# Differential heads of a decoder layer: probabilities times x first, then times the value weights

## What was changed

The differential heads form U = A x first (8 blocks of 128 dimensions, fp32, moving width 256 for the four heads together), scaled by the norm's gain on the way out of PSUM, and then U W, with the raw fp32 weights and two heads side by side. The projection of the differential values, with its splits of units 8 and 9 of before, is gone; the factor of each key's RMS norm goes into A. MoBA's values are projected first, into the slots' order given below. The mask is added on VectorE in the instruction that takes the maximum; it writes the masked scores to SBUF, where the exponential reads them. MoBA's probabilities are scaled on VectorE and turned by plain transposes; MoBA's product with V runs as pairs of 64x64 outputs. The output projection takes MoBA's half first.

```diff
-V_UNITS = ((8, 9), (10, 13))
-O_UNITS = (11, 12, 14, 15)
-SPLIT = (0, 1, 2, 3, 8, 9, 10, 13)
+V_UNITS = ((10, 11), (8, 9))
+O_UNITS = (14, 15, 12, 13)
+DIFF_V, MOBA_V = V_UNITS
+SPLIT = (0, 1, 2, 3, 8, 9)
...
-EXTRA_RAW = {"kn": 7, "sq": 9, "kt1": 10, "h0": 10, "h2": 10, "h1": 13, "h3": 13, "hi0": 13, "hi1": 13,
-             "v0": 13, "v1": 13, "kt0": 13}
+EXTRA_RAW = {"kn": 7, "sq": 8.5, "h1": 9, "h3": 9, "hi0": 9, "hi1": 9, "kt1": 9.3, "v0": 9.6, "v1": 9.6,
+             "h0": 11, "kt0": 11.5, "h2": 11.5}
...
+            def times_x(d):
+                act.wait_ge(u_done, d + 1)
+                nc.scalar.activation(UT[:, d], ps[:, V_BANK + d % 4, d // 4 * GROUP:(d // 4 + 1) * GROUP]
+                                     .rearrange("p (n q) -> p n q", q=OWN), ACT.Copy, scale=VEC[:, d:d + 1]).then_inc(u_ev, 1)
...
             def exps(p):
 
                 act.wait_ge(nb_s, p + 1)
-                if p >= 2:
-                    act.wait_ge(pt_s, p - 1)
-                nc.scalar.activation(PR[:, p % 2], ps[:, Q_BANK + p % 2], ACT.Exp, bias=NB[:, p:p + 1],
+                nc.scalar.activation(PR[:, p % 2], PR[:, p % 2], ACT.Exp, bias=NB[:, p:p + 1], scale=-1.0,
                                      accum_out=SUM[:, p:p + 1]).then_inc(ex_s, 1)
...
             def maxima(p):
 
                 dve.wait_ge(sc_s, p + 1)
-                nc.vector.tensor_reduce(NB[:, p:p + 1], ps[:, Q_BANK + p % 2], AX.X, ALU.max, negate=True).then_inc(nb_s, 1)
+                if p >= 2:
+                    dve.wait_ge(pt_s, p - 1)
+                nc.vector.tensor_tensor_reduce(PR[:, p % 2], ps[:, Q_BANK + p % 2], maskB, -1.0, LARGEST, ALU.add, ALU.min,
+                                               NB[:, p:p + 1]).then_inc(nb_s, 1)
 
             def turner(p):
 
@@ -639,13 +643,20 @@
                     dve.wait_ge(lam_s, 1)
                 r = RS[:, p:p + 1]
                 step(nc.vector.reciprocal(r, SUM[:, p:p + 1]))
-                if p >= 2:
-                    dve.wait_ge(pt_s, p - 1)
                 if p < DIFFS:
-                    ins = nc.vector.tensor_scalar(TURN[:, p % 2, 0:OWN], map_sum, r, LAMV, ALU.mult, ALU.mult)
+                    if p >= 2:
+                        dve.wait_ge(pt_s, p - 1)
+                    ins = nc.vector.tensor_scalar(TURN[:, p % 2], map_sum, r, LAMV, ALU.mult, ALU.mult)
                 else:
-                    ins = nc.vector.tensor_scalar(TURN[:, p % 2], ident, r, None, ALU.mult)
+                    ins = nc.vector.tensor_scalar(PR[:, p % 2], PR[:, p % 2], r, None, ALU.mult)
                 ins.then_inc(tn_s, 1)
...
+            def diff_by_key(p):
+
+                dve.wait_ge(pt_s, p + 1)
+                nc.vector.tensor_tensor(AT[:, :, p],
+                                        ps[:, PROB_BANK + p % 2, 0:TT * OWN].rearrange("p (k q) -> p k q", q=OWN),
+                                        RX.unsqueeze(2).broadcast_to([P, TT, OWN]), ALU.mult).then_inc(at_ev, 1)
...
+            k_rows(1, 2)
+            k_rows(1, 3)
             maxima(0)
             maxima(1)
-            k_rows(1, 2)
             turner(0)
             turner(1)
-            split_lo(10)
-            k_rows(1, 3)
+            diff_by_key(0)
             maxima(2)
+            diff_by_key(1)
             maxima(3)
-            k_norm(1)
             turner(2)
             turner(3)
-            split_lo(13)
+            k_norm(1)
+            diff_by_key(2)
+            diff_by_key(3)
             maxima(4)
             maxima(5)
             turner(4)
             turner(5)
-
-            dve.wait_ge(os_s, 1)
-            step(nc.vector.tensor_reduce(SO[0:OWN], OS[:], AX.X, ALU.add))
-            step(rsqrt(RO[0:OWN], SO[0:OWN], 1.0 / P, slice(0, OWN), DIFFS))
-            nc.vector.tensor_tensor(ON[:], ps[0:OWN, DIFF_BANK].rearrange("p (n d) -> p n d", d=P),
-                                    RO[0:OWN].unsqueeze(2).broadcast_to([OWN, DIFFS, P]), ALU.mult).then_inc(on_s, 1)
             maxima(6)
             turner(6)
             maxima(7)
             turner(7)
-            dve.wait_ge(pv_s, 1)
-            moba = ps[:, PROB_BANK].rearrange("p (n a q) -> p n a q", a=2, q=OWN)
-            nc.vector.tensor_copy(MIX[HEAD:P, DIFFS:PAIRS], moba[HEAD:P, :, 1]).then_inc(mv_s, 1)
+
+            dve.wait_ge(os_s, 1)
+            step(nc.vector.tensor_reduce(SO[:, 0:2], OS[:], AX.X, ALU.add))
+            step(rsqrt(RO[:, 0:2], SO[:, 0:2], 1.0 / P, slice(0, P), 2))
+            nc.vector.tensor_tensor(ON[:], ps[:, DIFF_BANK, 0:2 * P].rearrange("p (n d) -> p n d", d=P),
+                                    RO[:, 0:2].unsqueeze(2).broadcast_to([P, 2, P]), ALU.mult).then_inc(on_s, 1)
...
-                    pe.wait_ge(ex_s, p - 1)
-                bank = ps[:, Q_BANK + p % 2]
-                nc.tensor.matmul(bank, QB[:, p].rearrange("p a q -> p (a q)"), KTR[:, p], start=True, stop=False,
-                                 skip_group_check=True)
-                nc.tensor.matmul(bank, identB, maskB, start=False, stop=True,
-                                 skip_group_check=True).then_inc(sc_s, 1)
+                nc.tensor.matmul(ps[:, Q_BANK + p % 2], QB[:, p].rearrange("p a q -> p (a q)"), KTR[:, p], start=True,
+                                 stop=True, skip_group_check=True).then_inc(sc_s, 1)
...
-                cols = OWN if p < DIFFS else P
                 for kt in range(TT):
-                    ins = nc.tensor.matmul(ps[:, bank, kt * cols:(kt + 1) * cols], PR[:, p % 2, kt * P:(kt + 1) * P],
-                                           TURN[:, p % 2, 0:cols], start=True, stop=True, skip_group_check=True)
+                    of_keys = PR[:, p % 2, kt * P:(kt + 1) * P]
+                    if p < DIFFS:
+                        ins = nc.tensor.matmul(ps[:, bank, kt * OWN:(kt + 1) * OWN], of_keys, TURN[:, p % 2],
+                                               start=True, stop=True, skip_group_check=True)
+                    else:
+                        ins = nc.tensor.transpose(ps[:, bank, kt * P:(kt + 1) * P], of_keys, ident)
...
                 if tt == 1:
                     pe.wait_ge(kt_ev, 2)
                     turn_k(0, 2)
                     turn_k(0, 3)
...
+                if tt == 3:
                     pe.wait_ge(qn_s, 1)
                     for n in range(4):
                         ins = nc.tensor.transpose(ps[:, Q_BANK, n * P:(n + 1) * P], Q[:, n * P:(n + 1) * P], ident)
                     ins.then_inc(qt_s, 1)
...
+
+            def in_v_b(tt):
+                if tt == 0:
                     pe.wait_ge(qb_s, 2)
                     scores(0)
                     scores(1)
...
+                if tt == 1:
                     turn_p(0)
                     scores(2)
                     turn_p(1)
                     scores(3)
...
+                if tt == 3:
                     turn_p(2)
                     turn_p(3)
...
+
+            kv_unit(MOBA_V[0], 0, V_BANK, None, in_v_a)
+            kv_unit(MOBA_V[1], 1, V_BANK, v_done, in_v_b)
+
+            pe.wait_ge(kn_s, 2 * TT)
+            pe.wait_ge(at_ev, DIFFS)
+            pe.wait_ge(nb_s, DIFFS)
+            for n in range(4):
+                turn_k(1, n)
+
+            def probs_times_x(d):
+
+                if d < 4:
+                    pe.wait_ge(v_ev, d + 1)
+                else:
+                    pe.wait_ge(u_ev, d - 3)
+                bank = ps[:, V_BANK + d % 4, d // 4 * GROUP:(d // 4 + 1) * GROUP]
+                for kt in range(TT):
+                    ins = nc.tensor.matmul(bank, XTOK[:, kt, d * P:(d + 1) * P], AT[:, kt].rearrange("p n q -> p (n q)"),
+                                           start=kt == 0, stop=kt == TT - 1, skip_group_check=True)
+                ins.then_inc(u_done, 1)
+
+            probs_times_x(0)
+            probs_times_x(1)
+            scores(4)
+            scores(5)
+            probs_times_x(2)
+            turn_p(4)
+            scores(6)
+            probs_times_x(3)
+            turn_p(5)
+            scores(7)
+            probs_times_x(4)
+            turn_p(6)
+            probs_times_x(5)
+            turn_p(7)
+            probs_times_x(6)
+            probs_times_x(7)
+
+            for j in range(2):
+                for k in range(KT):
+                    u = DIFF_V[k // 4]
+                    if j == 0:
+                        if k % 4 == 0:
+                            raw_wait(pe, u)
+                        pe.wait_ge(u_ev, k + 1)
+                    for a in range(2):
+                        n = 2 * j + a
+                        at = k % 4 * COLS + n * P
+                        ins = nc.tensor.matmul(ps[a * OWN:(a + 1) * OWN, DIFF_BANK, j * P:(j + 1) * P], UT[:, k, n],
+                                               RAW[RAW_OF[u][0]][:, at:at + P], start=k == 0, stop=k == KT - 1,
+                                               skip_group_check=True)
+                    if j == 1 and k % 4 == 3:
```

(193 more changed lines are left out.)

## The program it belongs to

```python
h = rms_norm(x, attn_norm)                       # x: 512 tokens x 1024, fp32
mq, mk, mv, dq, dk, dv = split(h @ w_in)         # each 512 x 512
mq, mk, dq, dk = rope(rms_norm per head of 64)
# MoBA, 8 heads of 64: 2 blocks of 256, every past block is chosen -> plain causal attention
moba_out = softmax(mask(mq @ mk.T / 8)) @ mv
# differential, 4 heads: two maps each, values 128 wide
a = softmax(mask(q1 @ k1.T / 8)) - lam * softmax(mask(q2 @ k2.T / 8))
diff_out = rms_norm(a @ dv, diff_subln) * (1 - lambda_init)
x = x + concat(moba_out, diff_out) @ w_out
h = rms_norm(x, ffn_norm)
x = x + (silu(h @ w_gate) * (h @ w_up)) @ w_down  # FFN hidden 2816
```

## Baseline

| | |
|---|---|
| median of 3 runs | 220.95 us (219.99 to 235.94) |
| profiled execution | 221.39 us, span 219.1 us on the slowest core, others from 212.5 |
| busy | TensorE 207.4 us (95%), VectorE 94.1, ScalarE 77.9 |
| HBM read | 57.19 MB |
| window 93 to 126 us | TensorE busy 32.94 of 33, DMA share 0.26 |
| window 126 to 146 us | TensorE busy 19.22 of 20, DMA share 0.72 |
| window 146 to 180 us | TensorE busy 32.40 of 34, DMA share 0.99 |
| FFN | first gate/up matmul 152.4 us, last output sum 215.1 us, by the chain that ended last |

### Its profile

One profiled execution on the slowest core, in us unless ns is written; L12 is line 12 of the kernel. 1 busy time (PEld: TensorE's weight loads), 2 busy tenths in 40 slices (PEclk: granted clock), 3 DMA queues, 4 the chain that ended last, 5 costly groups with the idle time before them and its releaser, 6 DMA issues.

```text
span 219.1 us, 2518 instructions; the slowest of 8 cores (212.5 to 219.1 us)
## 1 busy us (share of the span) xinstructions
PE 207.4 (95%) x964; PEld 124.6 (57%) x964; DVE 94.1 (43%) x198; ACT 77.9 (36%) x134; POOL 1.2 (1%) x5
## 2 busy tenths in 40 slices
PE   7839999999999999999999999979999999999992
PEld 2337878888744876877868777563333333333330
DVE  0046654599993951998322620005422222222212
ACT  2054735970673203823441234140332222222310
POOL 2000000000000000000000000000000000000000
PEclk9966999999999999999999999999999999999998
DMA  4899999999999997004503239599999999999952
GB/s 78 120 368 362 319 329 324 351 332 325 356 325 332 348 341 283 9 0 162 224 0 102 90 130 419 175 295 320 342 331 339 345 335 351 333 348 336 377 211 48
DMA packets 9531, 57.60 MB, mean 263 GB/s; under 512 B 1200, under 2 KB 1200, under 8 KB 3248
## 3 DMA queue, kind: packets, MB, share of 16 engines
q1 hardware_dynamic: 8944, 56.41, 75.5%
q10 hardware_dynamic: 576, 1.05, 2.3%
HBM read 57.19 MB, written 0.26 MB: 262 GB/s over the span
## 4 chain that ended last, share of the span: by engine, by line
PE 91%; DMA 5%; DVE 1%; ACT 1%; issue 0%; DVEq 0%; SPq 0%; ACTq 0%
PE ps L780 33%; PE ps L774 14%; PE ps L776 14%; PE ps L775 14%; DMA x_by_dim<-xT 5%; PE ps L830 3%; PE ps L813 3%; PE ps L961 2%; PE ps L802 2%; PE ps L925 2%; PE ps L1006 1%; PE ps L815 1%; DVE h_by_dim L725 0%; PE ps L983 0%; DVE h_lo L560 0%
## 5 line engine op out<-in xcount | busy, mean ns | idle before, releaser
L774 PE MATMUL ps<-w_hi,h_hi 128*128 128x512 f32 x128 | 53.5, 418 | 4.0 <-DVE w_lo L565 4.0
L776 PE MATMUL ps<-w_hi,h_lo 128*128 128x512 f32 x128 | 51.7, 404 | 0.0
L775 PE MATMUL ps<-w_lo,h_hi 128*128 128x512 f32 x128 | 51.6, 403 | 0.0
L774 PEld LDWEIGHTS ps<-w_hi,h_hi 128*128 128x128 f32 x128 | 24.8, 194 | 13.2 <-ACT h_hi L346 4.4
L776 PEld LDWEIGHTS ps<-w_hi,h_lo 128*128 128x128 f32 x128 | 24.7, 193 | 6.1
L775 PEld LDWEIGHTS ps<-w_lo,h_hi 128*128 128x128 f32 x128 | 24.9, 194 | 5.7
L780 PE MATMUL ps<-w_raw,h_by_dim 128*64 128x512 f32 x96 | 22.2, 597 | 1.0 <-DVE h_by_dim L725 1.0
L743 DVE TENSOR_TENSOR gate_and_up<-gate_and_up_low_rows,ps 64x512 f32<-64x512 f32 x11 | 7.5, 679 | 33.3 <-ACT gate_and_up_low_rows L493 33.3
L493 ACT ACTIVATE gate_and_up_low_rows<-ps 64x512 f32<-64x512 f32 x11 | 6.5, 594 | 30.4 <-PE ps L780 30.4
L552 DVE TENSOR_TENSOR w_lo<-w_raw,w_hi 128x2048 fp32r<-128x2048 f32 x6 | 13.7, 2289 | 6.3 <-ACT w_hi L330 6.3
L330 ACT ACTIVATE w_hi<-w_raw 128x2048 fp32r<-128x2048 f32 x6 | 11.5, 1910 | 8.6 <-DMA w_raw<-wt 7.2
(11 more groups left out here) (127 smaller groups left out, 220.9 us busy)
## 6 DMA issues: line engine op xcount, KB each, us to landing
w_raw<-wt SPq DMA_DIRECT2D x31, 1024.0 KB, 22.6
w_raw_h<-wt SPq DMA_DIRECT2D x6, 1024.0 KB, 12.8
w_raw_kt<-wt SPq DMA_DIRECT2D x3, 1024.0 KB, 24.8
x_by_token<-xtok SPq DMA_DIRECT2D x4, 512.0 KB, 24.0
w_raw_kn<-wt SPq DMA_DIRECT2D x2, 1024.0 KB, 21.3
w_raw_sq<-wt SPq DMA_DIRECT2D x2, 1024.0 KB, 19.9
w_raw_hi<-wt SPq DMA_DIRECT2D x2, 1024.0 KB, 17.9
w_raw_v<-wt SPq DMA_DIRECT2D x2, 1024.0 KB, 21.7
```

The lines of the kernel that those rows point to most:

```text
L774: nc.tensor.matmul(ps[:, bank], HH[:, k, ts], hi, start=start, stop=False, skip_group_check=True)
L775: nc.tensor.matmul(ps[:, bank], HH[:, k, ts], lo, start=False, stop=False, skip_group_check=True)
L776: return nc.tensor.matmul(ps[:, bank], HL[:, k, ts], hi, start=False, stop=stop, skip_group_check=True)
```

## A guess before measuring

TensorE time from 67 us to the FFN was taken as the bound: 29.6 + 0.8 - 13.8 - 5.5, about 11 us saved, less 1 us of new waits. It predicted 210.5 us, range 206 to 215.5.

## Measured

The kernel now needs 8.6% less time.

The changed kernel takes 202.27 us (median of 4 runs, 200.28 to 204.21) against 220.76 us before: a ratio of 0.9145 [0.9092, 0.9198], 18.5 us less. The forecast was 210.5 us, with a range of 206 to 215.5; the direction was right, the size was not.

What follows compares the result with a forecast made beforehand.

Steps and rivals of the forecast that it cites:

- TensorE bounds the stage: From 67 us to the FFN: TensorE is busy almost without a gap, so TensorE time there is what counts.
- The work removed: Attention stage: differential value projection 22.5 us, product A V 3.6, mask matmuls 1.7, MoBA turns 1.8; together 29.6 us.
- The MoBA turns: Attention stage: 16 transposes take 1.75 us, four turning matmuls 0.89, so half of each of four turns saves 1.8 us.
- A x: Added in the attention stage: 32 fp32 matmuls with 256 columns at 0.43 us each, 13.8 us.
- U W: Added in the attention stage: 32 matmuls of 128 columns, 7 us at 0.22 each, 3.5 fully side by side; taken as 5.5.
- MoBA's product: Attention stage: 3.85 us before, stays about 3, a saving of 0.8 us in the net.
- New waits of TensorE: Softmax chain: less projection work as cover, first two turns probably wait about 1 us for VectorE; 1 us net taken.
- the four old short waits ahead of the FFN: Just before the FFN: the four short waits of the kernel before stay.
- The weights come early enough: FFN weights, needed 10 us earlier: slots free near 102 us, last transfer near 190 us, FFN stays TensorE-bound at 63 us.

## Looking back

### Why the prediction had the direction right and the size too small

The kernel became 18.5 us faster because TensorE has 15 us less to do between the values and the FFN, and waits 1.4 us less there. The projection of the differential values and the product A V, 26.1 us, gave way to A x and U W, 17.5 us; the masks, the MoBA turns and MoBA's product together took 6.0 us less. The forecast was 10.5 us less; its own terms add up to 10.1. Step by step:

- **TensorE bounds the stage, so its time there is what counts: right.** The stretch from the first value matmul to the FFN fell from 81.3 to 64.6 us on every core. With 32 groups of three projection matmuls put in again it grew by 22.49 us.
- **The work removed, taken as 29.6 us: nearly right.** The projection of the differential values is 22.5 us as forecast, the product A V 3.6, the masks 1.8 (0.22 each in the kernel that puts them back). The MoBA turns gave 2.2 us rather than 1.8: in the kernel before, two of the four took 1.09 us instead of 0.89, and now each takes 0.44.
- **A x, taken as 13.8 us: right.** Its six rows of the chain that ended last sum to 13.84 us: 32 fp32 matmuls with 256 columns, half the price of one with 512 (0.86 us), as the scores' rows of the kernel before told.
- **U W, taken as 5.5 us between 3.5 and 7: wrong, it is 3.65.** MoBA's product, taken as 3: wrong, it is 1.86. Both terms hedged on whether pairs of 64-row outputs overlap. With the pairs forced onto the same PSUM rows they took 7.13 and 3.67 us, so they overlap almost wholly. The Trainium skill says under TensorEngine Tiling (Array Packing), Theoretical Speedup, that a dimension of at most 64 allows up to twice the speed; this case's ratios are 1.95 and 1.97, so the trace agrees. The two terms hid 3.0 us.
- **New waits of TensorE, taken as 1 us: wrong in sign.** There are none, and 1.4 us of old waits (0.8 for the last value rows, 0.6 for the mixed rows) went as well. The forecast feared that the softmax chain would lose its cover with the projection. A x is the cover: with A x moved behind the scores and turns, TensorE waited 6.2 us and the stretch grew by 8.5 us or more. It also expected the four old short waits ahead of the FFN to stay. Two did, 0.5 us each for the FFN's normed input. The one for the value rows went with the new order: the last MoBA values are now out of PSUM near 99.5 us and used at 123.0 (no run isolates this). The one for the mixed rows went because MoBA's output now leaves PSUM in two halves, the first while TensorE computes the second: with both brought out behind the whole product, TensorE lost 0.9 us there again. This step is worth 2.4 us.
- **The weights come early enough, the last near 190 us: right on seven cores, and just missed on the slowest.** The last unit landed between 187.8 and 194.2 us on the seven, and their FFN took 63.6 us; on the slowest core it landed at 194.9 us, and the FFN took 64.7. So there is no slack left, and it was no small point: with four slots handed over only behind U W, TensorE's work unchanged, the FFN took 71.4 to 75.0 us and the ratio to the kernel before was 0.968 instead of 0.9145. Before, four of the eight cores already had their FFN stretched to between 64.1 and 65.8 us by late weights, though not the slowest core.

Counted up: 22.5 + 3.6 + 1.8 + 2.2 + 2.0 (MoBA's product, 3.85 to 1.86) - 13.8 - 3.65 is 14.7 us of work and 1.4 of waits, 16.1 of the 16.7 measured; the rest, 0.6, is not attributed. Of the 6.6 us between the forecast's 10.1 for the stage and this, the overlap of pairs is 3.0, the waits 2.4, the turns 0.4, the masks 0.1.

The last 1.8 us lie outside the stage. The fastest core of each execution went from a median span of 212.3 us in seven before to 195.6 in three after, 16.7 less like the stage; the slowest from 217.8 to 199.5, 18.3 less. TensorE has the same work ahead of the values in both, the slowest core of each profile is one of the latest already there, and its lateness differs by 3 us from one execution to the next. In the two profiles it reached the values at 70.17 us before and at 67.69 after, 2.5 us sooner, and its FFN took 1.1 us longer: 16.7 and 2.5 less 1.1 is the 18.1 us between their spans. Two variants of the changed kernel bear on it: with the masks, turns and MoBA's product put back as before the stage was 10.1 us shorter than before and the time, by its ratio, 9.4; with the pairs forced onto the same PSUM rows 11.3 and 11.6. There the stage accounts for the time within 0.7 us. That speaks for chance in the 1.8 us, but three executions of the changed kernel do not settle it.

The error was thus one of caution stacked: two terms were taken well inside their bounds although rows of the kernel before pointed to one end. It ran the queries' 16 own-row matmuls with 512 columns, two halves side by side, in the two L780 rows of its chain (L802 is a turn of keys; an fp32 matmul leaves two records):

```profile
62.05 5.30 PE ps L780 x24
67.34 1.02 PE ps L802 x8
68.37 1.87 PE ps L780 x8
```

That is 7.2 us, about half of 16 times 0.86, so pairs of 64 rows were already seen to overlap there. That they do so with 128 and 64 columns as well, no row of before showed; the changed kernel did.

### What to carry to other kernels

When one projection is wide in tokens and its product is needed for few rows, compare (A x) W with A (x W) in TensorE time, with the passes each needs; here 13.8 + 3.65 us replaced 22.5 + 3.6. Look for what stands beside a chain of small steps on other engines: independent products between the steps cost nothing and save the waits, and here the same products behind them left 6 us of idle time and cost some 2 us more in slower matmuls. A stage that gets shorter needs its successor's data earlier, so ask which buffers free themselves sooner before the gain is counted; here the slowest core's last unit was already 1 us late.

### What the runs showed of the hardware

**Idle TensorE is charged twice.** With A x behind the softmax, granted clock and busy time by stretch of 7 us on the profiled core (us, busy of TensorE, of its weight loads, of VectorE, ScalarE and GpSimd, clock, DMA share, GB/s):

```profile
98.00:105.00 7.00, 3.92 (x21) 2.34 (x19) 1.56 (x5) 3.72 (x8) 0.00 (x0) 1.00 0.85 267
105.00:112.00 7.00, 3.96 (x18) 2.18 (x19) 3.74 (x11) 3.85 (x9) 0.00 (x0) 0.95 1.01 290
112.00:119.00 7.00, 7.00 (x30) 6.03 (x29) 0.00 (x0) 1.56 (x4) 0.00 (x0) 0.81 0.99 359
```

TensorE was busy for 3.9 us of each 7 and was then granted 0.81 of its 2.4 GHz, which is a part of the stretch at 1.2 GHz, in a stretch in which it is busy throughout. Every core of this run has such a stretch of 7 us between 98 and 119 us, at 0.61 to 0.81. With A x in between, the clock is 1.00 in the same stretches on all eight.

**The start of the kernel spreads the cores.** Before, TensorE's chain began when x landed, after a transfer of 6.60 us on core 2 and of 10.71 us on core 7, 4.1 us later; core 7 reached the values 6.6 us later (70.17 against 63.55). In the stretch from 11 to 22 us, core 2 first, then core 7 (same columns):

```profile
11.00:22.00 11.00, 11.00 (x49) 8.84 (x48) 6.06 (x10) 5.63 (x10) 0.00 (x0) 1.00 1.01 320
```

```profile
11.00:22.00 11.00, 7.70 (x22) 6.16 (x23) 6.09 (x9) 5.69 (x9) 0.00 (x0) 0.69 1.01 363
```

Core 7 had idled first (4.0 us for its first operands), and the stretch has a granted clock of 0.69: its first 13 matmuls took 5.65 us against 3.13 on core 2, which is the other 2.5 of the 6.6 us.

**A plain fp32 transpose of 128x128 costs half a matmul of that size.** Four take 0.44 us, four matmuls 0.89 (MoBA's turns, in the changed kernel and in the one that puts the turns back as matmuls). The Trainium skill, under TensorE: Matmul & The Clock Gate, in its table Terms, calls the transpose mode four times faster for fp32. These transposes were two times faster than the matmuls, and the measurement decides; the rows do not name the mode they ran in.
